# Modulation products in column groups, attention scores one step further ahead, and one half of a convolution moved to diagonal matmuls

**Profile.** One profiled execution on the slowest core, in us unless ns is written; L12 is line 12 of the kernel. 1 busy time (PEld: TensorE's weight loads), 2 busy tenths in 40 slices (PEclk: granted clock), 3 DMA queues, 4 the chain that ended last, 5 costly groups with the idle time before them and its releaser, 6 DMA issues.

```text
span 2139.7 us, 49746 instructions
## 1 busy us (share of the span) xinstructions
PE 1838.2 (86%) x21464; PEld 1113.6 (52%) x21464; DVE 546.0 (26%) x1057; ACT 298.7 (14%) x595; POOL 161.4 (8%) x286
## 2 busy tenths in 40 slices
PE   6699998989699998899977399899769998878983
PEld 2478544445466664466534288444446664434551
DVE  0434566543300000000000645665320000000002
ACT  0232212111000000000000342212100000000001
POOL 3300000000000000000001330000000000000000
PEclk9799987898799999999998699878879999999996
DMA  8552233373046999999995494223827999999995
GB/s 267 152 166 70 79 119 99 119 292 141 16 179 259 360 408 406 408 403 395 409 407 187 149 226 137 97 89 125 327 73 296 383 409 406 413 406 408 408 407 201
DMA packets 159428, 551.03 MB, mean 258 GB/s; under 512 B 18314, under 2 KB 95180, under 8 KB 110212
## 3 DMA queue, kind: packets, MB, share of 16 engines
q1 hardware_dynamic: 127956, 487.88, 58.7%
q0 software_dynamic: 17040, 49.66, 8.2%
q10 hardware_dynamic: 14368, 12.59, 1.9%
HBM read 521.01 MB, written 29.07 MB: 257 GB/s over the span
## 4 chain that ended last, share of the span: by engine, by line
PE 65%; DMA 21%; DVE 8%; issue 2%; SPq 2%; ACT 2%; ACTq 0%; POOL 0%; DVEq 0%; POOLq 0%
PE ps L1875 20%; DMA arena<-in_w_down 13%; PE ps L1890 10%; PE ps L1638 7%; PE ps L1590 7%; DMA arena<-in_w_up 4%; PE ps L1632 4%; PE ps L1796 4%; DMA dring<-in_w_mod 2%; PE ps L1676 2%; PE ps L1855 2%; PE ps L1731 1%; DVE arena L1282 1%; DMA arena<-in_w_gate 1%; PE ps L1690 1%
## 5 line engine op out<-in xcount | busy, mean ns | idle before, releaser
L1875 PE MATMUL ps<-arena 128*32 128x256 f32 x11264 | 646.1, 385 | 66.6 <-DMA arena<-in_w_gate 38.2
L1875 PEld LDWEIGHTS ps<-arena 128*32 128x32 f32 x11264 | 358.0, 111 | 339.1 <-DMA arena<-in_w_gate 56.6
L1890 PE MATMUL ps<-arena 128*32 128x256 f32 x5632 | 331.3, 384 | 30.2 <-DMA arena<-in_w_down 24.3
L1890 PEld LDWEIGHTS ps<-arena 128*32 128x32 f32 x5632 | 179.3, 111 | 159.2 <-issue 41.7
L1555 DVE TENSOR_TENSOR arena<-arena,ps 128x256 f32<-128x256 f32 x88 | 33.1, 417 | 805.2 <-ACT arena L975 805.2
L1590 PE MATMUL ps<-dring,scol 128*2 128x256 f32 x768 | 197.1, 417 | 14.0 <-DMA dring<-in_w_mod 14.0
L1590 PEld LDWEIGHTS ps<-dring,scol 128*2 128x2 f32 x768 | 66.8, 91 | 133.4 <-issue 59.3
L975 ACT ACTIVATE arena<-ps 128x256 f32<-128x256 f32 x88 | 29.0, 381 | 564.0 <-PE ps L1875 564.0
L1638 PE MATMUL ps<-hT_hi,sub_hi 128*128 128x512 f32 (+2 forms) x240 | 92.9, 387 | 6.4 <-DVE sub_lo L1171 6.4
L1549 DVE COPY arena<-ps 128x512 f32<-128x512 f32 x46 | 31.8, 691 | 249.4 <-PE ps L1855 249.4
L1171 DVE TENSOR_TENSOR sub_lo<-dring,sub_hi 128x768 fp32r<-128x768 f32 (+2 forms) x54 | 55.8, 1036 | 150.8 <-ACT sub_hi L845 150.8
(11 more groups left out here) (243 smaller groups left out, 1650.5 us busy)
## 6 DMA issues: line engine op xcount, KB each, us to landing
arena<-in_w_gate SPq DMA_DIRECT2D x128, 1024.0 KB, 14.2
arena<-in_w_up SPq DMA_DIRECT2D x128, 1024.0 KB, 16.3
arena<-in_w_down SPq DMA_DIRECT2D x128, 1024.0 KB, 20.9
dring<-in_w_mod SPq DMA_DIRECT2D x48, 1024.0 KB, 5.3
dring<-in_w_in SPq DMA_DIRECT2D x12, 1536.0 KB, 10.7
yd<-arena ACTq DMA_DIRECT2D x176, 64.0 KB, 7.8
rows<-modd POOLq DMA_DIRECT2D x20, 512.0 KB, 6.5
dring<-in_w_out SPq DMA_DIRECT2D x4, 1536.0 KB, 6.3
```

Source lines behind the costliest of these rows:

```text
L1875: mm = pe.matmul(psum[j][32 * g:32 * g + 32, at:at + QW], xT3[:, kk, 32 * j:32 * j + 32], w[:, c * D + g * QW:c * D + (g + 1) * QW], start ...
L1890: mm = pe.matmul(psum[3 + j][32 * g:32 * g + 32, 0:QW], gT4[:, j, c, 32 * m:32 * m + 32], w[:, c * D + g * QW:c * D + (g + 1) * QW], start ...
```

**Old kernel.**

| | before |
|---|---|
| time, median of three | 2133.13 us |
| time of the profiled execution | 2141.59 us |
| its span | 2139.7 us |
| PE / DVE / ACT / POOL busy | 1838.2 / 546.0 / 298.7 / 161.4 us |
| mean granted clock of PE | 0.919 |
| PE busy in 400 to 438 us (tail of layer 0's mixer) | 38.0 of 38 us |
| PE busy in 1380 to 1500 us (mixer of layer 1, most of it) | 108.73 of 120 us |

**Computes.**

```python
for l in range(DEPTH):
    mx = split((silu(c) @ w_mod[l] + b_mod[l]), 6)        # latent tokens
    mc = split((silu(c_ctx) @ w_mod[l] + b_mod[l]), 6)    # context tokens
    hx = rmsnorm(x, g_mix[l]) * (1 + mx[1]) + mx[0]
    hc = rmsnorm(xc, g_mix[l]) * (1 + mc[1]) + mc[0]
    px, pc = hx @ w_in[l], hc @ w_in[l]
    ...                                                   # o_gla and o_na from px, pc
    u = a * sigmoid(gate)                                 # conv branch, 256 channels
    o_conv = silu(layernorm(depthwise_conv(u, conv_w[l], 31 taps) + conv_b[l]))
    x = x + mx[2] * (concat(gla_output(o_gla), o_na, o_conv) @ w_out[l])
    h2 = rmsnorm(x, g_ffn[l]) * (1 + mx[4]) + mx[3]
    x = x + mx[5] * moe(h2)                               # xc alike, in layer 0 only
```

**Patch.** A modulation unit was one quarter of a part's 1024 result columns for all 1024 rows of the weights; it becomes a quarter of the rows for all 1024 columns. The resident operand `scol` is widened from 2 to 32 columns with zeros, and each weight row block is multiplied in four column groups of the array, group g giving result columns 256g to 256g+255 on partitions 32g to 32g+31 of one PSUM bank (`macc`, bank 7), which sums over the four units. The bias is added once per part, from rows spread in the same way, and the result is written to DRAM by two transfers per part. Banks 4 to 6 are handed out in turn. The scores of NA step n+2 are computed in step n, behind the transposes. Convolution half 0 leaves DVE: ACT scales the identity by each tap's column, PE multiplies the padded input by it, adding up in columns 384 to 511 of the banks 0 to 3, and ACT evicts the sum with its bias.

```diff
-MU = D // MW
+MU = KD // 2
-        scol = sb("scol", [P, KD, 2])
+        scol = sb("scol", [P, KD, 32])
+        NRING = 3
+        macc = psum[7]
         def take(pe, *key):
-            if n >= 4:
-                pe.wait_ge(*emptied(*jobs[n - 4]))
-            return psum[4 + n % 4]
+            if n >= NRING:
+                pe.wait_ge(*emptied(*jobs[n - NRING]))
+            return psum[4 + n % NRING]
+        def taps_at(l, n):
+            of = len(GROUPS) * sum(na_between(l))
+            return share(range(CK), n, of) if n < of else []
+        def conv_acc(t):
+            return psum[t][:, GWID:GWID + P]
...
 # loads
-                c0 = part * D + u * MW
-                dense_load(("mod", l, pu), wide(io["w_mod"][l, :, c0:c0 + MW]))
+                dense_load(("mod", l, pu), lambda slot: [
+                    (slot[:, 0:2 * D].rearrange("p (k n) -> p k n", k=2),
+                     io["w_mod"][l, u * 256:(u + 1) * 256, part * D:(part + 1) * D].rearrange("(p k) n -> p k n", k=2))])
...
-                    pool.dma_start(modd[ml, :, part * D:(part + 1) * D], mod_rows(ml, part)[0]).then_inc(*dma("modd", ml, part))
+                    for s_ in range(2):
+                        pool.dma_start(modd[ml, s_, part * D:(part + 1) * D].rearrange("(g n) -> g n", g=4),
+                                       spread(mod_rows(ml, part)[0], s_)).then_inc(*dma("modd", ml, part))
...
 # ACT
+                def diagonals(n):
+                    for j in taps_at(l, n):
+                        if j >= NDG:                       # NDG = 12 buffers
+                            act.wait_ge(*past("tapped", l, j - NDG))
+                        did(act.activation(diag(j), ident, ACT.Identity, scale=ccol[:, 0, j:j + 1]), "diag", l, j)
                 def na(steps):
                     for n in steps:
                         if n + 1 < len(lst):
                             na_exp(n + 1)
+                        diagonals(n + 2)
...
+                        for t in tiles_out(l):
+                            did(act.activation(ca4[:, 0, t // NX, t % NX * P:(t % NX + 1) * P], conv_acc(t), ACT.Identity,
+                                               bias=ccol[:, 0, CK:CK + 1]), "cevac", l, t)
...
 # DVE
-                taps = [(j, ct) for j in range(CK) for ct in range(2)]
+                taps = [(j, 1) for j in range(CK)]
...
-                        if n + 1 < len(lst):
-                            na_max(n + 1)
+                        na_finish(n)
+                        if n + 2 < len(lst):
+                            na_max(n + 2)
                         for j, ct in mine[:1]:
                             tap(j, ct)
-                        na_finish(n)
                         for ml, (part, u) in share(mod_units(l), n, len(lst)):
                             mod_out(ml, part, u)
...
-                did(dve.tensor_tensor(row[:, sl], full("mod", ml, part, u)[0:2, 0:MW], row[:, sl], ALU.add),
-                    "w_dve", "mod", ml, part, u)
+                if u < MU - 1:
+                    return
+                did(dve.tensor_tensor(row, macc[:, 0:MW], bias_, ALU.add), "w_dve", "modp", ml, part)
...
 # PE
-                b = take(pe, "mod", ml, part, u)
                 pe.wait_ge(*landed("mod", ml, (part, u)))
+                if u == 0 and mod_before(ml, part):
+                    pe.wait_ge(*emptied("modp", *mod_before(ml, part)))
                 w = slabs(("mod", ml, (part, u)))
-                for kk in range(KD):
-                    mm = pe.matmul(b[0:2, 0:MW], scol[:, kk, :], w[:, kk * MW:(kk + 1) * MW], start=kk == 0, stop=kk == KD - 1)
+                for k in range(2):
+                    for g in range(4):
+                        mm = pe.matmul(macc[32 * g:32 * g + 32, 0:MW], scol[:, 2 * u + k, :], w[:, k * D + g * MW:k * D + (g + 1) * MW],
+                                       start=(u, k) == (0, 0), stop=(u, k) == (MU - 1, 1))
...
                 def na(steps):
                     for n in steps:
                         h, t = lst[n]
-                        if n + 1 < len(lst):
-                            scores(n + 1)
...
                         full(mm, "pt", l, h, t)
+                        if n + 2 < len(lst):
+                            scores(n + 2)
                         for ml, (part, u) in share(mod_units(l), n, len(lst)):
                             mod_unit(ml, part, u)
+                        for j in taps_at(l, n):
+                            conv_tap(j)
...
+                def conv_tap(j):
+                    pe.wait_ge(*past("diag", l, j))
+                    for t in tiles_out(l):
+                        at = t % NX * P + j
+                        mm = pe.matmul(conv_acc(t), diag(j), cp4[:, 0, t // NX, at:at + P], start=j == 0, stop=False, skip_group_check=True)
+                    mm.then_inc(*up("tapped", l, j))
```

More of the change, by code:

```diff
@@ L94, in constants @@
     parts["window"] = np.where((ck >= c0) & (ck < c0 + NKW), 0.0, -1e30)
-    parts["iota4"] = np.tile(np.arange(NG), (P, 1))
-    parts["iota16"] = np.tile(np.arange(E), (P, 1))
-    parts["iotab"] = np.tile(np.arange(TAB), (P, 1))
     parts["iota64"] = np.tile(np.arange(U), (P, 1))
@@ L154, in build, with iota @@
         const = sb("const", [P, NCONST])
+        def iota(n):
+            return cst("iota64")[:, 0:n]
         def cst(name):
@@ L272, in build @@
         jobs = []
+        NRING = 3
+        macc = psum[7]
         def bank_of(key):
-            return psum[4 + known.get(("order",), {}).get(key, 0) % 4]
+            return psum[4 + known.get(("order",), {}).get(key, 0) % NRING]
         def take(pe, *key):
@@ L328, in mod_rows, with mod_before, spread @@
             at = 2 + seq.index((ml, part)) % 2
-            return rows[0:2, at, :], rows[0:2, 5 - at, :], at, 5 - at
+            return [rows[:, at, i * MW:(i + 1) * MW] for i in range(3)] + [at]
+        def mod_before(ml, part):
+            seq = [x for seq in [MOD_EARLY] + [mod_late(l) for l in range(DEPTH)] for x in seq]
+            n = seq.index((ml, part))
+            return seq[n - 1] if n else None
+        def spread(x, s_):
+            return x[s_::32, :]
         def mod_units(l):
@@ L472, in norm_act, with diag @@
                 turned(tiles[-1])
+        NDG = 12
+        def diag(j):
+            return hT[:, NT * NWID + j % NDG * P:NT * NWID + (j % NDG + 1) * P]
+        def taps_at(l, n):
[3 more added lines that the diff above has]
+            return psum[t][:, GWID:GWID + P]
         def stat2(f):
@@ L635, in _ @@
             pool.memset(bacol[:, :, :], 0.0).then_inc(*up("fill", "bacol"))
+            pool.memset(scol[:, :, :], 0.0).then_inc(*up("fill", "scol"))
+            pool.memset(rows[:, 2:4, :], 0.0).then_inc(*up("fill", "rows"))
             pool.memset(tb[:, :], 0.0).then_inc(*up("fill", "tb"))
             def mod_load(ml, part, what):
-                row, gain, at, gain_at = mod_rows(ml, part)
-                dst, at, src = {"bias": (row, at, io["b_mod"][ml:ml + 1, part * D:(part + 1) * D]),
-                                "gain": (gain, gain_at, io["g_mix" if part == 1 else "g_ffn"][ml:ml + 1, :])}[what]
+                _, bias_, gain, at = mod_rows(ml, part)
+                dst, src = {"bias": (bias_, io["b_mod"][ml, part * D:(part + 1) * D]),
+                            "gain": (gain, io["g_mix" if part == 1 else "g_ffn"][ml, :])}[what]
                 for s_ in range(2):
-                    pool.dma_start(dst[s_:s_ + 1, :], src).then_inc(*dma(f"mrow{at}", ml, part, what))
+                    pool.dma_start(spread(dst, s_), src.rearrange("(g n) -> g n", g=4)).then_inc(*dma(f"m{what}{at}", ml, part))
             def mod_parts(seq, behind=lambda j: None, meanwhile=lambda: None):
@@ L650, in gained @@
                     return j < len(seq) and seq[j][1] in (1, 4)
+                if (0, 1) == seq[0]:
+                    pool.wait_ge(*past("fill", "rows"))
                 mod_load(*seq[0], "bias")
@@ L896, in na_exp @@
                     did(act.activation(na_sc(b)[:, 0:kn], full("s", l, h, t)[:, 0:kn], ACT.Exp,
-                                       bias=stat[:, 16 + b:17 + b], accum_out=stat[:, 20 + b:21 + b]),
+                                       bias=stat[:, 16 + n % 4:17 + n % 4], accum_out=stat[:, 20 + n % 4:21 + n % 4]),
                         "w_act", "s", l, h, t)
@@ L903, in na @@
                             na_exp(n + 1)
+                        diagonals(n + 2)
[4 more added lines that the diff above has]
+                        did(act.activation(diag(j), ident, ACT.Identity, scale=ccol[:, 0, j:j + 1]), "diag", l, j)
+                act.wait_ge(*past("w_full", *sub_key(l, len(SUBS) - 1)))
+                act.wait_ge(*emptied("cc", l))
+                diagonals(0)
                 na_exp(0)
+                diagonals(1)
                 for n_g, (d, f) in enumerate(GROUPS):
@@ L927, in tail @@
                     nt = len(tiles_out(l))
```

(57 more changed lines are left out.)

**Effect.** The kernel needs nearly the same time, 0.33% more.

The changed kernel takes 2140.63 us, median of nine runs (2137.57 to 2145.12), against 2134.38 us for nine runs of the kernel before; the ratio is 1.0033 with a 95% interval of 1.0021 to 1.0045. It is slower by a third of a per cent; 2061 us was forecast. (The profiled executions alone would mislead: 2138.76 us after, 2141.59 us before.)

A forecast was written before the change was run, and what follows sets the result against it. PE was taken to set the pace where the change acts. Gains of 38 us in layer 0, 24 us in layer 1 and 10 us at the start sum to 72 us, so 2061 us, range 2030 to 2100.

The forecast's parts named there:

- A modulation unit falls from 3.54 to 0.9 us: Modulation products on PE: column groups give back 21 us in early units, 63 in layer 0, 42 in layer 1.
- The start gains 10 us: Kernel start, waiting for loads: 4 KB pieces instead of 1 KB and slots released sooner may give 10 us.
- The diagonals cost 46 us of PE and relieve DVE by 33 us: Convolution taps: diagonals add 31 us of PE in layer 0, 15 in layer 1; DVE loses 33 of 66.9 us.
- Scores a step further ahead shorten the dependent steps.: Attention steps in the groups: earlier scores were set against PE's added waiting for DVE and ACT; no size of its own.
- 38 and 24 us: Gains taken for layer 0 and layer 1, beside net PE work falling by 32 and 27 us.
- The way to the other side: Attention steps: exposed exponential chain, three banks, ACT's diagonals and sinking clock lose the gain, add 16 us: 2149 us; slower 0.04.
- The clock: Layer 0's group stretch, part of the slower case: granted clock, 0.83 there, sinks with PE's gaps; no separate size or chance.

**Why the prediction was wrong.**

The forecast was 2061 us, a gain of about 72 us; measured were 2140.63 us against 2134.38, ratio 1.0033 (1.0021 to 1.0045). The main cause: the scores of attention step n+2 were given the PSUM bank that scores n+1 occupy, since a step used three banks of a ring of three. PE therefore waited for exponential n+1, which ACT, in its fixed order, did only after a group's eight GLA exponentials. At the head of three groups in each layer PE stood about 7 us, with the modulation unit, the diagonals and the output product queued behind the wait; all its waits for this exponential came to 61 us, 3 us before the change. Of them 44.6 us stood at the scores, nearly all in six waits of about 7 us. Moving only that exponential ahead on ACT gave 2077.63 us, giving only the scores another bank gave 2079.08 us, and putting only the scores back to one step ahead gave 2074.98 us.

Point by point:

- **A modulation unit falls from 3.54 to 0.9 us, 126 us less PE work in all.** The mechanism was right: PE's time in these products fell from 197.1 to 74.7 us, by 122 us. A unit took 1.00 us at the high clock and 1.86 us at the low one. Alone, the column groups (with one PSUM bank fewer to hand out) made the kernel 2073.25 us, 60 us less than before.
- **The start gains 10 us.** It gained 12: the early units ended at 44 instead of 56 us. PE's work up to there fell by more, from 34.9 to 16.4 us; the rest went into waits for loads. How much of the 12 us came from longer pieces and how much from slots released sooner was not taken apart.
- **The diagonals cost 46 us of PE and relieve DVE by 33 us.** Their busy time on PE was 63.9 us in the changed kernel, 18 us more than reckoned: 0.25 us a matmul at the high clock as forecast (1.98 us for eight), more at the low one. The taps on DVE fell by 30 us, from 66.9 to 36.9 us. For the time they did not matter: with the scores one step ahead, 2073.25 us without and 2074.98 us with them; with the scores two ahead, 2141.7 and 2140.63 us.
- **"Scores a step further ahead shorten the dependent steps."** This step failed. PE's own work was reckoned to fall by 32 us in layer 0 and 27 us in layer 1, and the gains were then put at 38 and 24 us: the earlier scores were to make up for more waiting in the groups. Neither the waiting nor the help was priced by itself, and what the earlier scores would wait for was not asked. Layer 0's mixer became 8 us longer (230.4 to 238.7 us) and layer 1's kept its length (164.0 to 163.6 us). With the exponential moved ahead they were 207.5 and 136.2 us, gains of 23 and 28 us, together 51 of the 62 us forecast. The scores further ahead brought nothing even when they did not block: 2077.63 and 2079.08 us with them, 2074.98 us without. The rest of the change, without them, gains 59 us of the 72 forecast.
- **The way to the other side** that was named (steps no longer filled by long products lay open the chain from maximum to exponential to transposes, three banks, diagonals in the way on ACT, a sinking clock, 2149 us) was put at 4 in 100. The time came out near it, but its mechanism was right only in part. Three banks and the clock had their share. The short products and the diagonals had not: with both, and only the scores back at one step ahead, the kernel took 2074.98 us. And most of the waiting was not in the chain to the transposes but at the scores, which waited for a bank. That could be read from the diff by counting: order of the jobs in a step, banks in the ring, and which earlier job holds the bank that a product takes.
- **The clock.** It was named as part of that way, and it is the second part of the price, not a cause of its own: with column groups alone the mean granted clock in layer 0's mixer was lower still, 0.73, and the mixer took 202.9 us. In layer 0's mixer the same PE instructions were busy 187.8 us in the changed kernel at a granted clock of 0.79, and 176.9 us with the exponential moved, at 0.83. So of the 31 us between them 20 were idle time and 11 slower work after it. The scores' 512-column matmul shows the two levels, 1.2 and 2.4 GHz: 2.07 us after the 7.35 us wait, 1.12 us where PE had gone on without one. The granted clock was 1.00 in the 4.3 us of work before that wait and 0.50 in the 5 us after it. The Trainium skill ("TensorE: Matmul & The Clock Gate", Part 1) tells of a clock gate with two states, full rate and half rate, set by how busy PE has been; the granted clocks on both sides of this wait agree.

Of the 63 us that moving the exponential gave, the two mixers account for 31 and 27 us. Another 3 us fell between them (from the start of layer 0's output product to the first scores of layer 1, 885.1 us in the changed kernel and 882.1 us with the exponential moved). The remaining 2 us are the difference between the medians, which lie 63 us apart, and the profiled executions, which lie 61 us apart. What stays open is what shortened the stretch between the mixers, and why the scores two steps ahead bring nothing once they no longer wait for a bank.

**What to carry to other kernels.**

Before a product is issued further ahead, count the jobs between it and the one whose buffer it takes: with k jobs a step in a ring of k buffers, each job takes the buffer of its own predecessor. Issued one step further ahead, it does so before that predecessor has been read, and the lead becomes a wait on that reader. In an engine that works in order, such a wait also stops everything queued behind it, so look where the reader stands in the other engine's order. Putting the independent work in front of the instruction that may wait should help too, but no run here tried it. When work taken from the busiest engine brings nothing, look in its list of waits for a releaser that wasn't there before.

**What the runs showed of the hardware that was not expected.**

A pause can cost PE twice. After a wait of 7.35 us the next products ran at half the clock (granted clock 0.50 for 5 us; 2.07 us instead of 1.12 for the scores, 1.93 instead of 1.07 for a modulation unit), and over one mixer slower work added 11 us to 20 us of waiting. A low mean clock is still no sign of a slow kernel: with column groups alone that mixer had a granted clock of 0.73 and took 202.9 us, with half of the taps added as diagonals 0.83 and 206.4 us. Column groups kept their worth at either level: a unit of eight matmuls took 1.86 us at the low clock, still about half of the 3.54 us that it took before at the high one.
